# Attention units between the projection products, ranking at other places, quartered GpSimd splits and permuted expert rows in a two-block network

**Trace summary.** The page is one execution under the profiler, slowest core; times in us unless marked ns, Lnnn a source line. Parts: engine busy times, 40 slices in busy tenths (PEclk is TensorE's granted clock), DMA queues, the critical chain, the costliest instruction groups (busy, mean ns, idle before and its releaser), DMA issues.

```text
span 1448.7 us, 15752 instructions
## 1 busy us (share of the span) xinstructions
PE 1331.7 (92%) x6512; PEld 897.3 (62%) x6512; DVE 636.9 (44%) x966; ACT 452.4 (31%) x710; POOL 141.5 (10%) x90
## 2 busy tenths in 40 slices
PE   7999899999979898899999879979999898899998
PEld 7886644444439766644444438866587645687776
DVE  3896311112154564411122144628468735545444
ACT  3695110111023453110111023452255411334332
POOL 5000200000000000200000000025066302000000
PEclk9999899999999958799999998989799999999999
DMA  9703989999974505679999964514033314336360
GB/s 339 245 1 126 368 317 393 393 393 395 396 270 170 175 0 184 223 296 393 394 393 394 395 230 153 176 59 174 1 106 127 116 58 174 116 117 230 118 232 29
DMA packets 134657, 321.23 MB, mean 222 GB/s; under 512 B 4007, under 2 KB 4404, under 8 KB 134202
## 3 DMA queue, kind: packets, MB, share of 16 engines
q1 hardware_dynamic: 131440, 308.57, 57.7%
q0 software_dynamic: 2592, 11.42, 2.2%
q10 hardware_dynamic: 554, 0.23, 0.1%
HBM read 317.02 MB, written 3.18 MB: 221 GB/s over the span
## 4 chain that ended last, share of the span: by engine, by line
PE 64%; SPq 13%; DVE 13%; ACT 4%; DMA 4%; issue 2%; POOL 1%; DVEq 0%; ACTq 0%; POOLq 0%
PE bank L1395 31%; PE bank L1558 13%; SPq L700 13%; PE bank L1463 3%; PE bank L1550 3%; PE bank L1847 3%; DMA arena<-in_moe_w_down_dram 3%; PE bank L1371 2%; PE bank L1694 1%; DVE arena L2447 1%; DVE w_lo L641 1%; ACT w_hi L913 1%; PE bank L1600 1%; PE bank L1712 1%; DVE arena L1966 1%
## 5 line engine op out<-in xcount | busy, mean ns | idle before, releaser
L913 ACT ACTIVATE w_hi<-ring 128x2048 fp32r<-128x2048 f32 (+1 forms) x96 | 180.2, 1882 | 284.2 <-PE bank L1395 259.9
L641 DVE TENSOR_TENSOR w_lo<-ring,w_hi 128x2048 fp32r<-128x2048 f32 (+1 forms) x76 | 170.3, 2243 | 202.2 <-ACT w_hi L913 201.8
L1395 PE MATMUL bank<-w_hi,x_hi 128*128 128x512 f32 (+1 forms) x432 | 121.3, 404 | 22.0 <-DVE x_lo L1921 10.9
L1395 PE MATMUL bank<-w_hi,x_lo 128*128 128x512 f32 (+1 forms) x432 | 118.1, 397 | 0.0
L1395 PE MATMUL bank<-w_lo,x_hi 128*128 128x512 f32 (+1 forms) x432 | 117.1, 394 | 0.0
L1558 PE MATMUL bank<-ring,moe_x 128*64 128x512 f32 x384 | 113.0, 594 | 3.5 <-DMA arena<-in_moe_w_up_dram 1.9
L1558 PE MATMUL bank<-arena,moe_x 128*64 128x512 f32 x384 | 113.0, 594 | 2.0 <-DMA arena<-in_moe_w_up_dram 2.0
L641 POOL TENSOR_TENSOR w_lo<-ring,w_hi 128x2048 fp32r<-128x2048 f32 x20 | 94.9, 4745 | 145.8 <-ACT w_hi L913 145.8
L1395 PEld LDWEIGHTS bank<-w_hi,x_hi 128*128 128x128 f32 x432 | 81.2, 196 | 42.1 <-issue 18.6
L2132 DVE TENSOR_TENSOR y_r<-bank,y_r 128x512 fp32r<-128x512 f32 x32 | 22.1, 692 | 174.4 <-ACT y_r L913 174.4
L1395 PEld LDWEIGHTS bank<-w_hi,x_lo 128*128 128x128 f32 x432 | 83.9, 197 | 17.5
(11 more groups left out here) (328 smaller groups left out, 1961.9 us busy)
## 6 DMA issues: line engine op xcount, KB each, us to landing
ring<-in_w_in_dram SPq DMA_DIRECT2D x15, 2048.0 KB, 7.8
ring<-in_moe_w_gate_dram SPq DMA_DIRECT2D x12, 2048.0 KB, 18.9
arena<-in_moe_w_down_dram SPq DMA_DIRECT2D x12, 2048.0 KB, 19.4
arena<-in_moe_w_gate_dram SPq DMA_DIRECT2D x12, 2048.0 KB, 20.3
ring<-in_moe_w_down_dram SPq DMA_DIRECT2D x12, 2048.0 KB, 19.8
ring<-in_moe_w_up_dram SPq DMA_DIRECT2D x12, 2048.0 KB, 19.1
arena<-in_moe_w_up_dram SPq DMA_DIRECT2D x12, 2048.0 KB, 20.0
wslots<-in_moe_w_up_dram SPq DMA_DIRECT2D x8, 2048.0 KB, 19.6
```

What stands on the lines that cost most here:

```text
L641: ops.tensor_tensor(part(w_lo, label, hb).bitcast(F32R), ring_half(label, hb), part(w_hi, label, hb), ALU.subtract).then_inc(lo_made[hb], 1)
L913: return s.activation(dst, src, ACT.Copy)
L1395: last = mm(bank(use_)[:, at:at + cols], still, moving, start=start and opens and (hb, n, k) == (0, 0, 0), stop=stop and closes and (hb, n ...
```

**Timings so far.**

- median of 3 runs: 1447.67 us (1445.93 to 1449.92)
- the profiled execution, its span: 1450.38 us, 1448.7 us
- busy: PE, DVE, ACT, POOL: 1331.7, 636.9, 452.4, 141.5 us
- PE products of `warm` (L1371), 160 of them: 82.4 us
- a low half block of 128x2048, mean: DVE (L641), POOL (L641): 2.243, 4.745 us
- PE in the projections of the second block, 870 to 939 us: 68.23 us busy
- DMA in the first expert stage, 293 to 415 us: 394 GB/s

**Computes.**

```python
# first block, layer 0: convolution, norm, mixture of experts, norm; layer 1:
q = x @ w_q; kv = x @ w_kv                           # 2 x 8 heads of 64; values 8 x 128
a = softmax(s1 + bias) - lam * softmax(s2 + bias)    # causal, two score maps per head
of = rms_norm(a @ v) * subln_g * (1 - lambda_init)
x = layer_norm(ALPHA * x + of @ w_o)
x = layer_norm(ALPHA * x + grouped_moe(x))           # top 2 of 16 experts, hidden width 512
# second block
proj = rms_norm(x) @ w_in
sc = sum_h relu(qi_h @ ki.T) * wi_h                  # index scores, causal
_, idx = lax.top_k(sc, 64)                           # only these keys are attended
y_attn = softmax(q @ k_sel.T * scale + bias) @ v_sel # 8 heads of 64
y_hgrn = rms_norm(hgrn2(...)) * silu(hg)             # gated recurrence
y_conv = cb * short_conv(cc * ch)
mixed = sum of g_i * (y_i @ w_up_i) over the three branches
x = x + mixed @ w_out
x = x + square(relu(rms_norm(x) @ w_up)) @ w_down
```

**Patch.**

1. First attention: projections now come per half of the heads (k, q, v of heads 0 to 3, then of 4 to 7), and scores, transposes and value products of the 16 head units stand between the units of later products, those of `wo` included. `wo` is split by rows instead of columns.
2. Second attention: index scores come straight after the projection `aq`, the search for the largest (`largest`) runs during `hf`, `hq`, `hi`, the eight units run inside the products `cc`, `ch`, `cb`; the short convolution moves into the loop over decay levels of the recurrence.
3. The low parts of `hq`, `hi` and `cc` go from DVE to POOL, and each POOL split is issued as four pieces.
4. `split_product` waits for the high part, and for the low part only before its third pass.
5. Expert weights: partition p takes eight (or four) neighbouring rows instead of every 128th, so that its share of an expert is one contiguous stretch; tokens and hidden values are permuted to match. Scatters use four banks, gathers two.
6. The branches run in the order attention, convolution, recurrence, with the recurrence's transposes before its own product.
7. The `warm` products in both attentions and before the recurrence's transposes go.

```diff
+            def during_k(hb, n):
+                if (hb, n) == (0, 0):
+                    scores(2)
+                    weights_T(0)
+                elif (hb, n) == (0, 1):
+                    evacuated(("v", 0))
+                    weighted(0)
...
+            keys("k", 1, steps=during_k)
+            keys("q", 1, steps=during_q)
+            linear_tok(("v", 1), ("v", 1), steps=during_v, order=[(hb, t) for t in range(NT) for hb in range(2)])
...
-                    pe.wait_ge(lo_made[hb], nth_split(label, i) + 1)
+                    if opening:
+                        pe.wait_ge(hi_made[hb], nth_split(label, i) + 1)
...
+                        if n == 2 and opening:
+                            pe.wait_ge(lo_made[hb], nth_split(label, i) + 1)
...
-            warm(("o", 0), 7)
...
-            warm(("p2T", 0, 0, 0), 16)
...
+            channels("cc", steps=during_cc)
+            channels("ch", steps=during_ch)
+            channels("cb", steps=during_cb)
+            weighted2(7)
...
-            for label in ("ch", "cb", "hg", *[("gates", j) for j in range(6)], ("out", 0)):
+            for label in ("hq", "hi", "cc", "ch", "cb", "hg", *[("gates", j) for j in range(6)], ("out", 0)):
                 for hb in range(2):
-                    low(pool, g, label, hb)
+                    low(pool, g, label, hb, pieces=4)
...
             def expert_rows(l, kind):
-            return a[f"moe_w_{kind}"][l].rearrange("e (k p) n -> p e k n", p=P)
+            return a[f"moe_w_{kind}"][l].rearrange("e (p k) n -> p e k n", p=P)
...
-                    use(("sc", l, u, t, h), 4 + h)
+                    use(("sc", l, u, t, h), 2 + 2 * t + h)
...
+            branch(0, yaT)
+            pe.wait_ge(sem("yc"), 1)
+            branch(2, ycT)
+            pe.wait_ge(sem("yh"), NT)
...
+            branch(1, yhT)
```

More of the change, by code:

```diff
@@ L442, in program @@
         use_transposes("rm0")
-        for name in ("ikw", "akv", "aq"):
+        for name, b in (("ikw", 0), ("akv", 2), ("aq", 0)):
             for t in range(NT):
-                use_lin((name, t))
+                use((name, t), b + t)
+        use("iqT", 4)
+        use("ikT", 5)
+        for qt in range(NT):
+            for b in range(2):
+                use(("is", qt, b), 6 + b)
+        for name, b in (("hf", 2), ("hq", 0), ("hi", 2)):
+            for n in range(2):
+                use((name, n), b + n)
         for b in range(2):
@@ L1123, in _, with keys_out, values_out @@
             high_T("ln1")
[L1125 to L1141, removed]
+            def keys_out(name, dst, g):
+                ready(act, (name, g, 0))
+                free(copy(dst[:, 2 * g:2 * g + 2, :], bank((name, g, 0))[:].rearrange("p (c t) -> p c t", c=2)), (name, g, 0))
+            def values_out(g):
+                ready(act, ("v", g, 0))
+                free(copy(vtok[:, 0, g * HALF:(g + 1) * HALF], bank(("v", g, 0))[:]), ("v", g, 0))
             def weights(u):
@@ L1167, in _ @@
[L1167 to L1173, removed]
-            root_ahead()
[L1175 to L1179, removed]
@@ L1180, in _, with head_squares @@
-            high_T("o", R_SUBG)
-            highs(("wo", 1))
+                if u + 2 < len(units):
+                    weights(u + 2)
+            def head_squares(qt, g):
+                freed(act, ("o", qt, g))
+                for h in range(4):
+                    at = 4 * g + h
+                    if qt:
+                        act.wait_ge(sem("oms"), 8 * g + h + 1)
+                    s.activation(osq[:, at * VD:(at + 1) * VD], otok[:, qt, at * VD:(at + 1) * VD], ACT.Square,
+                                 accum_out=oms[:, qt, at:at + 1]).then_inc(sem("oms"), 1)
@@ new lines, in head_roots, with tile_root @@
+            def head_roots(g):
+                act.wait_ge(sem("oms"), 8 * (g + 1))
+                heads = slice(4 * g, 4 * g + 4)
+                s.activation(ostd[:, :, heads], oms[:, :, heads], ACT.Sqrt, scale=1.0 / VD, bias=eps_ln[:])\
+                 .then_inc(sem("ostd"), 1)
+            def tile_root(t):
+                act.wait_ge(sem("oms"), 8 + 4 * (t + 1))
+                s.activation(ostd[:, t, 4:8], oms[:, t, 4:8], ACT.Sqrt, scale=1.0 / VD, bias=eps_ln[:])\
+                 .then_inc(sem("ostd"), 1)
@@ new lines, in _ @@
+            keys_out("k", kT, 0)
+            highs(("v", 0))
+            keys_out("q", qT, 0)
+            high(("k", 1), 0)
+            weights(0)
+            weights(1)
+            high(("k", 1), 1)
+            values_out(0)
+            weights_T(0)
+            weights_T(1)
+            high(("q", 1), 0)
+            weights_T(2)
+            keys_out("k", kT, 1)
+            high(("q", 1), 1)
+            weights_T(3)
+            weights_T(4)
+            head_squares(0, 0)
+            high(("v", 1), 0)
@@ new lines, in _ @@
+            weights_T(5)
+            keys_out("q", qT, 1)
+            high(("v", 1), 1)
+            weights_T(6)
+            weights_T(7)
+            weights_T(8)
+            head_squares(1, 0)
+            head_roots(0)
+            values_out(1)
+            high(("wo", 0), 0)
+            weights_T(9)
+            high(("wo", 0), 1)
+            weights_T(10)
+            for b in range(2):
+                heads_high(b, slice(2 * b, 2 * b + 2), slice(0, T))
+            weights_T(11)
@@ L1182, in _ @@
+            weights_T(12)
+            weights_T(13)
+            root_ahead()
+            head_squares(0, 1)
+            tile_root(0)
+            weights_T(14)
+            high(("wo", 1), 0)
+            weights_T(15)
+            heads_high(2, slice(4, 8), slice(0, P))
+            high(("wo", 1), 1)
+            head_squares(1, 1)
+            tile_root(1)
+            heads_high(3, slice(4, 8), slice(P, T))
             root_ahead()
@@ L1249, in _ @@
                     free(last, ("is", qt, b))
[L1251 to L1261 removed]
+            high("hq", 0)
+            act.wait_ge(sem("qk_ms"), 1)
@@ new lines, in _, with channels_out @@
+            s.activation(qkstd, qkms, ACT.Sqrt, scale=1.0 / HD, bias=eps_rms[:]).then_inc(sem("qk_std"), 1)
+            high("hq", 1)
+            def channels_out(name, dst, b):
+                ready(act, (name, b))
+                free(copy(dst[:, 2 * b:2 * b + 2, :], bank((name, b))[:].rearrange("p (c t) -> p c t", c=2)), (name, b))
+            for b in range(2):
+                channels_out("hf", zf, b)
+            high("hi", 0)
+            freed(act, ("hf", 1))
+            s.activation(ez, zf, ACT.Abs).then_inc(sem("hz"), 1)
@@ new lines, in _ @@
+            act.wait_ge(sem("hz"), 1)
+            s.activation(ez, ez, ACT.Exp, scale=-1.0).then_inc(sem("hz"), 1)
+            act.wait_ge(sem("hz"), 2)
+            s.activation(ez, ez, ACT.Ln, bias=one1[:]).then_inc(sem("hz"), 1)
+            high("hi", 1)
+            s.activation(kk, zf, ACT.Sigmoid, scale=-1.0).then_inc(sem("hk"), 1)
+            for b in range(2):
+                channels_out("hq", qh, b)
+            ready(act, ("qaT", 0))
+            free(copy(qaT[:, 0:2, :], bank(("qaT", 0))[:].rearrange("p (c t) -> p c t", c=2)), ("qaT", 0))
@@ new lines, in _ @@
+            weights2(0)
+            weights2(1)
+            weights2_T(0)
+            high("ch", 0)
+            weights2_T(1)
+            act.wait_ge(sem("isc"), NT)
+            channels_out("cc", cc, 0)
+            high("ch", 1)
+            channels_out("cc", cc, 1)
+            weights2_T(2)
+            weights2_T(3)
+            high("cb", 0)
+            weights2_T(4)
+            high("cb", 1)
+            weights2_T(5)
+            high("hg", 0)
+            weights2_T(6)
+            channels_out("cb", cb, 0)
@@ L1287, in _ @@
+            weights2_T(7)
+            high("hg", 1)
+            channels_out("cb", cb, 1)
             for n in range(len(LEVELS) + 1):
@@ L1371, in warm, with split_product @@
                     mm(bank(label)[:, 0:cols], ident[:], moving[:, 0:cols], start=True, stop=True)
-            def split_product(label, units, w_moves, xh=x_hi, xl=x_lo, i=0, bias=None, start=True, stop=True,
-                              between=None):
-                rows_ = half_rows(label)
-                for hb in range(2):
-                    if hb and between is not None:
-                        between()
-                    pe.wait_ge(lo_made[hb], nth_split(label, i) + 1)
+            def split_product(label, units, w_moves, xh=x_hi, xl=x_lo, i=0, start=True, stop=True, between=None,
+                              steps=None, arrives=None, order=None):
+                rows_, n_units = half_rows(label), len(units)
+                order = order or [(hb, u) for hb in range(2) for u in range(n_units)]
+                for at_, (hb, u) in enumerate(order):
+                    if (hb, u) == (1, 0) and between is not None:
+                        between()
+                    if steps is not None:
+                        steps(hb, u)
```

(176 more changed lines are left out.)

752 lines of the change are left out of this document (386 added, 366 removed).

**After the run.** Change in run time: -7.2%.

The changed kernel takes 1342.23 us, median of 4 runs (1341.76 to 1344.21), against 1446.8 us for the kernel before (median of 4 runs): a ratio of 0.9279, 95% interval 0.9258 to 0.930. It is 104.6 us faster; 78 us had been forecast.

A forecast was written before the change was run, and what follows sets the result against it. TensorE was taken to bound nearly every stage, in both attentions tied to a chain through the other engines. Savings of 25, 33, 5, 9, 2 per layer and about 2 us summed to 78 us, so 1370 us, from 1335 to 1410.

The forecast's parts named there:

- The forecast of the first attention: First attention's heads, 499 to 563 us: placed between dense products they cost about their own work; 25 us saved.
- The second attention: Stretches 939 to 956 and 983 to 1046 us: moving attention work inside the projections could save 45 us; 33 counted.
- this discount: Second attention: ranking and POOL splits hold TensorE up somewhere in cc, so 33 us counted instead of 45.
- The decay levels: Level loop: the short convolution adds DVE work, but quarters should shorten waits behind POOL splits; 5 us saved.
- The recurrence's tail: End of the recurrence, 13 us: mostly hides behind two branches; 9 us saved.
- The expert stages: Both expert stages: transfers, not banks, set the end; longer rows may help a little, 2 us per layer.
- Waiting for the high part first: Split products: waiting for the high part first gives about 2 us.
- The strongest way to a slower kernel: 24 units could each hold the projections some 3.5 us behind DVE, ACT and POOL, 84 us in all; about 1454 us.
- The sum: Whole kernel: the terms' savings sum to 78 us, giving 1370 us.

**Why it came out as it did, and where the prediction stood.**

**The main cause.** The kernel became 104.6 us faster because TensorE, which runs most of the kernel, lost less time in three places to waits, to products that nobody reads and to a lower clock. Over the profiled executions its busy time fell from 1331.7 to 1248.6 us, 44.0 us of that in such products (82.4 us before, 38.4 after), and its idle time from 117.0 to 92.0 us. Projections, second attention and decay levels went from 284.1 to 232.5 us: putting the eight heads back behind the products costs 20.7 us, putting ranking and convolution back too another 10.3 us, and issuing each GpSimd split whole, with everything else as changed, 25.0 us. These costs are not parts that add up to the 51.6 us, as no run undid all three together, and where the heads were put back, the unread products that once ran between them were not. The two expert stages gave 30.1 us by the traces; with rows and banks both put back the kernel took 1373.96 us, 31.7 us more. The first attention gave 18.1 us by the traces; no run undid it by itself. Nor did one undo by itself the move of three products' low parts to GpSimd, the removal of the unread products, or the order of the branches.

**The forecast of the first attention, 25 us, was right in kind and too high.** It assumed that the heads would cost their own work at full clock, and that the unread products and the waits would go. The products went, 8.3 us of them, and the clock of the stretch rose from 0.83 to 0.93; but TensorE's idle time, which was counted as gone, rose from 10.3 to 15.7 us. The heads cost about their own work while they stand between projections: from 420 to 500 us TensorE is busy 79.60 of 80 us at a clock of 0.98. But half of the units have to run after the last projection, beside the output product, and there TensorE waits. Its waits from 500 to 556 us in the kernel after (who waited for whom, us in total, times, longest):

```profile
PE bank L1770 <- DVE arena L2502: 6.0, 3, 4.1
PE bank L1780 <- ACT arena L934: 4.3, 3, 2.1
PE bank L1477 <- DVE x_lo L2528: 3.4, 2, 1.9
PE bank L1780 <- DVE arena L2514: 1.2, 1, 1.2
```

These are the chain of a unit (difference of the two maps on VectorE, copy on ScalarE) and the low parts of the attention's output: 14.9 us in these four lines, twice the 7 us that were missing.

**The second attention: 45 us were counted as possible and 33 forecast, because ranking and the splits on GpSimd were expected to hold TensorE up; 46.7 us came.** The step that failed is this discount. Ranking starts at 869 us and the first scores at 896, with VectorE busy all the way, and TensorE's waits in the whole stretch are 8.5 us in sum. Splits on GpSimd would indeed have held it up: with whole splits the stretch takes 142.6 us instead of 129.0, a gain of 33.1 us, near the 33 forecast. The quarters removed what the discount was for; the forecast counted on them in the decay levels only.

**The decay levels: 5 us forecast, 4.9 came, and the reason given, quarters shorten VectorE's waits behind GpSimd, is what the run with whole splits showed.** The sizes inside were off, though, so the near agreement is partly luck: whole splits cost about 15 us there, three times the net 5 us, and the convolution moved in costs 3.1 us. Over the kernel the quarters are worth 25.0 us. The Trainium skill, in "SBUF — State Buffer", section "Who interferes with whom", says that a VectorE instruction with two SBUF inputs contends with a GpSimd instruction that reads SBUF, and that the port pair they share is an exclusive lock. By that, a VectorE sum can be held until the GpSimd instruction under way has ended, and the trace agrees: a sum of 512 columns, 691 ns at its shortest, took 4479 ns at the median beside splits of 4640 ns, and 933 ns beside pieces of 1570.

**The recurrence's tail: 9 us forecast, 7.7 came.** Two branches run while VectorE and ScalarE finish the recurrence, as forecast; no run undid this part by itself.

**The expert stages: 4 us forecast, 30 came. This is the step that failed worst.** The prediction read that transfers, not banks, set the end, and that longer rows may help a little, 2 us per layer. The first half was right of the kernel before: TensorE was 112 of 122 us busy and DMA moved 394 GB/s. What was missed is that this rate belongs to the shape of the transfer. Stretches of 16 KB per partition instead of 2 and 4 KB brought about 428 GB/s in the slices of the page where DMA runs undisturbed, 8.6% more; with the rows alone put back it fell to 394 again and the kernel took 1367.9 us. Once the weights came faster, the next limit was TensorE's pair of experts at 29.02 us, and the added banks lowered it to 27.79 us; with the banks alone put back the kernel took 1364.63 us. Neither part brings much by itself (6.1 and 9.3 us), both bring 31.7. That they lie so close can be estimated from these rates: a pair's six blocks of 2 MB need 31.9 us at 394 GB/s and 29.4 us at 428, beside pairs of 29.02 and 27.79 us on TensorE; weights loaded ahead of the stage cover the rest for a while, as with the old rows TensorE first ran into missing weights at 296 us. A first limit that is close to a second one hides what the second is worth: TensorE at 92% busy beside a DMA at its rate was the sign of it. The permutation has a small price: GpSimd's addition into the permuted tokens takes 5.54 us where it takes 4.51 with the rows put back, and the first gather begins 18.3 us after the scaling of the tokens instead of 17.2.

The Trainium skill, in "DMA: Bandwidth & Descriptors", section "Where 436 GB/s comes from", puts the ceiling of the transfer fabric at 435 GB/s and lets the memory side, about 358 per core, bind for loads from HBM. The runs agree with the first figure, 428 GB/s being close below it; with one core running, the second did not bind, since even the old rows came at 394.

**Waiting for the high part first, 2 us forecast:** the output product and MLP, which have 34 of the 96 half blocks and little else of the change, became 1.7 us shorter. But the first stretch, with 12 of them, became 1.1 us longer, and no run undid this part by itself, so its worth is not shown.

**The strongest way to a slower kernel,** in which each of 24 units holds the projections for 3.5 us, did not come about: in the second attention TensorE's waits are 8.5 us for eight units and all else, and the long waits of the first attention stand where no projection is left to fill them.

**The sum:** 1370 us was forecast, 27.8 us too high. The measured time lies between the bounds of 1335 and 1410 us because they were wide, not because the terms were right: the expert stages were put 26 us too low and the second attention 14 us, the first attention 7 us too high.

**What to carry to other kernels.**

When an attention's heads pass through three engines, spread their parts between dense products that need only TensorE, and start ranking where its engine would wait otherwise; run behind the products, the same eight heads cost 20.7 us more. Where a stage has two limits of nearly the same size, price them together: each of two changes here brought under 10 us alone and both 31.7 us. Before a rate of DMA is taken as a limit, look at the length of its contiguous rows, and before work is moved to GpSimd, at the length of its instructions beside VectorE operations with two operands in SBUF.

**What the hardware showed that was not expected.**

- The rate of loads still depended on the contiguous length beyond 2 KB: 394 GB/s with rows of 2 and 4 KB, 426 to 429 with stretches of 16 KB, for transfers of 2 MB each. Lengths between were not measured.
- A VectorE sum of 512 columns with both operands in SBUF took 691 ns at best and 5057 ns at worst while GpSimd worked on 2048 columns. Cutting the GpSimd instruction into quarters made GpSimd slower by 35% per half block (4640 to 6280 ns) and the kernel faster by 25.0 us.
- With nothing but the heads to run, TensorE was granted 0.54 of its clock, where the same heads between products saw 0.95 over their whole stretch.
